# A hybrid encoder layer in float32: the weight tiles of the core's own tokens unsplit, in two column halves of TensorE

**Trace summary.** How to read it: one execution, slowest core, us unless ns; L and a number is a source line. 1 busy time by engine, 2 the same in 40 slices (tenths; PEclk the granted TensorE clock), 3 DMA queues, 4 the chain that set the end, 5 groups by cost and what they waited for, 6 DMA issues and landing times.

```text
span 1032.9 us, 14441 instructions; the slowest of 8 cores (1005.1 to 1032.9 us)
## 1 busy us (share of the span) xinstructions
PE 916.4 (89%) x4404; PEld 705.2 (68%) x4404; DVE 870.9 (84%) x1341; ACT 773.5 (75%) x1356; POOL 202.2 (20%) x166
## 2 busy tenths in 40 slices
PE   6989998999999989989998869999798889888885
PEld 5767776767776777767876659897695788433332
DVE  6999998879879898898867888865678999889887
ACT  6767776877867879779767858665668888878775
POOL 2323320312303122021025470100000331001000
PEclk9999999999999999999999978888778999999998
DMA  8988987887887888888899836569999999999995
GB/s 262 296 261 286 300 267 218 244 240 251 251 242 238 265 266 266 269 234 252 252 304 309 281 107 217 183 218 303 295 278 317 323 313 308 316 322 315 315 314 197
DMA packets 148972, 276.22 MB, mean 267 GB/s; under 512 B 16224, under 2 KB 20896, under 8 KB 148512
## 3 DMA queue, kind: packets, MB, share of 16 engines
q1 hardware_dynamic: 148752, 275.17, 86.3%
q10 hardware_dynamic: 144, 0.13, 0.1%
HBM read 274.19 MB, written 1.05 MB: 266 GB/s over the span
## 4 chain that ended last, share of the span: by engine, by line
PE 41%; DVE 26%; DMA 20%; ACT 6%; issue 4%; POOL 2%; SPq 0%; DVEq 0%; ACTq 0%; POOLq 0%
DVE w_lo L1003 15%; DMA w_raw<-w_out 9%; DMA w_raw<-w_in 9%; PE heavy L551 8%; PE heavy L552 7%; PE heavy L553 7%; PE light L510 7%; PE light L511 6%; DVE lo_more L1003 4%; ACT w_hi L751 3%; PE side L594 2%; POOL kT L1277 1%; DVE r_hl L1220 1%; DMA raw_more<-w_out 1%; DVE l_n L1131 1%
## 5 line engine op out<-in xcount | busy, mean ns | idle before, releaser
L1003 DVE TENSOR_TENSOR w_lo<-w_raw,w_hi 128x512 fp32r<-128x512 f32 x792 | 571.8, 769 | 124.5 <-ACT w_hi L751 119.3
L751 ACT CAST w_hi<-w_raw 128x512 fp32r<-128x512 f32 x792 | 470.2, 619 | 197.3 <-DMA w_raw<-w_in 124.8
L551 PE MATMUL heavy<-x_hl,w_hi 128*128 128x512 f32 (+1 forms) x512 | 189.8, 371 | 33.8 <-DVE w_lo L1003 31.0
L552 PE MATMUL heavy<-x_hl,w_hi 128*128 128x512 f32 (+1 forms) x512 | 181.1, 354 | 0.0
L553 PE MATMUL heavy<-x_hl,w_lo 128*128 128x512 f32 (+1 forms) x512 | 180.7, 353 | 0.0
L551 PEld LDWEIGHTS heavy<-x_hl,w_hi 128*128 128x128 f32 x512 | 97.4, 190 | 69.0 <-DVE w_lo L1003 56.3
L510 PE MATMUL light<-w_hi,x_hl 128*128 128x512 f32 x320 | 133.6, 418 | 11.8 <-DVE w_lo L1003 10.4
L511 PE MATMUL light<-w_lo,x_hl 128*128 128x512 f32 x320 | 125.4, 392 | 0.0
L552 PEld LDWEIGHTS heavy<-x_hl,w_hi 128*128 128x128 f32 x512 | 97.5, 190 | 11.9 <-issue 1.2
L553 PEld LDWEIGHTS heavy<-x_hl,w_lo 128*128 128x128 f32 x512 | 97.5, 190 | 11.0
L551 PE MATMUL heavy<-m_hl,w_hi 128*128 128x256 f32 x256 | 81.7, 319 | 6.7 <-DVE w_lo L1003 6.7
(11 more groups left out here) (240 smaller groups left out, 1489.3 us busy)
## 6 DMA issues: line engine op xcount, KB each, us to landing
w_raw<-w_in SPq DMA_DIRECT2D x576, 256.0 KB, 4.8
w_raw<-w_out SPq DMA_DIRECT2D x172, 256.0 KB, 9.3
w_raw<-w_mem SPq DMA_DIRECT2D x104, 256.0 KB, 5.8
raw_more<-w_out SPq DMA_DIRECT2D x84, 256.0 KB, 9.2
x_raw<-xT SPq DMA_DIRECT2D x15, 512.0 KB, 6.2
raw_more<-w_mem SPq DMA_DIRECT2D x24, 256.0 KB, 8.0
m_raw<-memT SPq DMA_DIRECT2D x8, 512.0 KB, 8.2
mrow<-mem_rows SPq DMA_DIRECT2D x8, 512.0 KB, 8.4
```

The costliest lines, as they stand in the source:

```text
L551: pe.matmul(acc, wh[:, c], u_hi, start=start and n % per == 0, stop=False, **check)
L552: pe.matmul(acc, wh[:, c], u_lo, start=False, stop=False, **check)
L751: act.copy(hi_of(u), raw_of(u)).then_inc(hi_ready, 1)
L1003: dve.tensor_tensor(lo_of(u), raw_of(u), f32(hi_of(u)), ALU.subtract).then_inc(lo_ready, 1)
```

**Starting point.**

- time, median of 3 runs: 1044.35 us (1040.28 to 1044.78)
- span of the profiled execution, slowest core: 1032.9 us
- PE busy: 916.4 us (89%)
- PEld busy: 705.2 us (68%)
- DVE busy: 870.9 us (84%)
- ACT busy: 773.5 us (75%)
- POOL busy: 202.2 us (20%)
- moved by DMA: 276.22 MB, mean 267 GB/s
- chain that ended last: PE 41%, DVE 26%, DMA 20%, ACT 6%

**Task.**

```python
u = rmsnorm(h, pre_g)
proj = u @ w_in          # q_att, k_att, v_att, x_lru, q_mem, z_att, z_lru, z_mem
y_att = windowed_gqa_sink(q_att, k_att, v_att, sink)          # window of +-128 tokens
xc = centred_depthwise_conv(x_lru, conv_w, conv_b)
y_lru = h_fwd + h_bwd                                         # two RG-LRU scans over all 512 tokens
kv = rmsnorm(mem, mem_g) @ w_mem_kv                           # km, vm
y_mem = memory_cross_attention(q_mem, km, vm)
y = concat([rmsnorm(y_att, g_att) * silu(z_att),
            rmsnorm(y_lru, g_lru) * silu(z_lru),
            rmsnorm(y_mem, g_mem) * silu(z_mem)])
return h + rmsnorm(y @ w_out, post_g)
```

**Patch.** A light tile is no longer split. It goes to TensorE as float32, against 64 stationary columns of unsplit tokens (`own_f`, `y_pk`, `r_f`), and its result goes to PSUM partitions 0 to 63 for even k and 64 to 127 for odd k. The two sums are added when the bank is read, as the sums of high and low parts were before. For the memory values (`L_MV`) the two halves hold the two heads instead of even and odd k. The low ring `w_lo` is now written for heavy tiles alone, the high ring has 4 slots, and the raw ring of the last stage 20 instead of 16. The copies that packed the own tokens again (`own_pk`) and the low parts of `y_pk` and of the rows of the memory values are gone; ScalarE writes `own_f` with each tile of x.

```diff
-RAW, RAW_OUT = 10, 16
-HI, HI_OUT = 8, 12
+RAW, RAW_OUT = 10, 20
+HI = 4
+HEAVY_UNITS = [u for u, entry in enumerate(ORDER) if entry[0] == "H"]
+HEAVY_INDEX = {u: n for n, u in enumerate(HEAVY_UNITS)}
...
             def light(u, b, k):
-                bank = light_bank(b)
+                bank, w = light_bank(b), raw_of(u)
+                pe.wait_ge(raw_in[ring_slot(u, RAW, RAW_OUT)], 16 * fill_of[u])
                 if L_MV <= b < L_OUT:
 
-                    pe.wait_ge(r_lod, k + 1)
+                    pe.wait_ge(r_held, k + 1)
                     for e in range(2):
-                        rows, c = r_hl[:, k % R_RING, 2 * (b - L_MV) + e, :, :], slice(e * N_MEM, (e + 1) * N_MEM)
-                        pe.matmul(bank[:, c], rows, hi_of(u)[:, c], start=(k == 0 and e == 0), stop=False,
-                                  skip_group_check=True)
-                        mm = pe.matmul(bank[:, c], rows, lo_of(u)[:, c], start=False, stop=(k == KT - 1),
-                                       skip_group_check=True)
+                        c = slice(e * N_MEM, (e + 1) * N_MEM)
+                        mm = pe.matmul(bank[e * OWN:(e + 1) * OWN, c], r_f[:, k % R_RING, 2 * (b - L_MV) + e, :], w[:, c],
+                                       start=(k == 0), stop=(k == KT - 1))
                     return mm
                 if b >= L_OUT:
-                    rows = y_pk[:, k, :, :]
+                    rows = y_pk[:, k, :]
                     if k % 8 == 0:
-                        pe.wait_ge(y_lod, GROUPS_READY[k // 8])
-                elif b >= OWN_PK_FROM:
-                    rows = own_pk[:, k, :, :]
-                    if k == 0:
-                        pe.wait_ge(own_copied, 4)
+                        pe.wait_ge(y_packed, GROUPS_READY[k // 8])
                 else:
-                    rows = x_hl[:, k, OWN_CHUNK, :, :]
-                pe.matmul(bank[:, :], rows, hi_of(u), start=(k == 0), stop=False)
-                return pe.matmul(bank[:, :], rows, lo_of(u), start=False, stop=(k == KT - 1))
+                    rows = own_f[:, k, :]
+                    if b < 3:
+                        pe.wait_ge(x_owned, k + 1)
+                half = k % 2 * OWN
+                return pe.matmul(bank[half:half + OWN, :], rows, w, start=(k < 2), stop=(k >= KT - 2))
...
             def split(u):
                 act.wait_ge(raw_in[ring_slot(u, RAW, RAW_OUT)], 16 * fill_of[u])
-                after(act, unit_done, free_count(u, HI, HI_OUT))
+                n = HEAVY_INDEX[u]
+                if n >= HI:
+                    act.wait_ge(unit_done, HEAVY_UNITS[n - HI] + 1)
                 act.copy(hi_of(u), raw_of(u)).then_inc(hi_ready, 1)
...
             for u in range(N):
-                split(u)
+                if u in HEAVY_INDEX:
+                    split(u)
...
             def split(u):
-                dve.wait_ge(hi_ready, u + 1)
+                dve.wait_ge(hi_ready, HEAVY_INDEX[u] + 1)
                 dve.tensor_tensor(lo_of(u), raw_of(u), f32(hi_of(u)), ALU.subtract).then_inc(lo_ready, 1)
```

More of the change, by code:

```diff
@@ L145 @@
 X_FREE_AT = X_FREE // 2
-OWN_PK_FROM = 11
 RMS_AT = 58
@@ L151 @@
 LRU_AT = [LRU1_AT + 5 + 18 * t for t in range(4)] + [K_AT + 3 + 19 * t for t in range(4)]
-OWN_AT_SLOT = LRU_AT[-1] + 17
 M_RMS_AT = MEM_AT + 9
@@ L215, in hymba @@
         mrow_lo = at(mrow_at, "mrow_lo", [P, MROWS, 2, BW], F32R)
-        raw_more_at = R.now
         raw_more = R("raw_more", [P, RAW_OUT - RAW, BW])
-        lo_more = at(raw_more_at, "lo_more", [P, RAW_OUT - RAW, BW], F32R)
-        hi_more = R("hi_more", [P, HI_OUT - HI, BW], F32R)
         o_pk = R("o_pk", [P, HEADS, P])
@@ L223, in hymba @@
         R = Region(base + X_BYTES // 2, base + X_BYTES)
-        y_pk = R("y_pk", [P, KT, 2, OWN], F32R)
+        y_at = R.now
+        y_pk = R("y_pk", [P, KT, OWN])
+        R.now = y_at + KT * 2 * OWN * 4
         y_rows = R("y_rows", [P, HEADS, P])
@@ L230, in hymba @@
         v_rows = R("v_rows", [P, 3, BW])
-        r_hl = at(qT_at, "r_hl", [P, R_RING, MEM_HEADS, 2, OWN], F32R)
-        assert used["r_hl"] <= R.now
+        r_f = at(qT_at, "r_f", [P, R_RING, MEM_HEADS, OWN])
+        assert used["r_f"] <= R.now
         km_at = R.now
@@ L243, in hymba @@
         pairsum = R("pairsum", [P, P])
-        Y = Region(base + X_BYTES // 2, used["y_pk"])
+        Y = Region(y_at, y_at + KT * 2 * OWN * 4)
         mask = Y("mask", [P, KEYS])
@@ L256, in hymba @@
         w_hi = R("w_hi", [P, HI, BW], F32R)
+        own_f = R("own_f", [P, KT, OWN])
         par = R("par", [P, N_PAR])
@@ L290, in hymba @@
         own_sq = at(used["x_acc"], "own_sq", [P, 2, OWN])
-        own_pk = at(xc_at, "own_pk", [P, KT, 2, OWN], F32R)
-        assert used["own_pk"] <= R.now
         xo_pk = at(xc_at, "xo_pk", [P, HEADS, P])
@@ L315, in hymba @@
         mrow_in = [sem(f"mrow_in{c}") for c in range(MROWS)]
-        mrow_hid, mrow_lod, r_done, r_hid, r_lod = (sem(n) for n in ("mrow_hid", "mrow_lod", "r_done", "r_hid", "r_lod"))
+        mrow_hid, mrow_lod, r_done, r_held = (sem(n) for n in ("mrow_hid", "mrow_lod", "r_done", "r_held"))
         decay_dve, decay_act = sem("decay_dve"), sem("decay_act")
@@ L321, in hymba @@
             sem(n) for n in ("l_sq", "l_reset", "l_neg", "l_mult", "l_ix", "l_b", "l_scan", "l_y"))
-        own_copied = sem("own_copied")
+        x_owned = sem("x_owned")
         rope_in, k_swapped, k_roped, q_roped = (sem(n) for n in ("rope_in", "k_swapped", "k_roped", "q_roped"))
@@ L329, in hymba @@
         y_sq, y_total, y_root, y_rstd, y_gated = (sem(n) for n in ("y_sq", "y_total", "y_root", "y_rstd", "y_gated"))
-        y_turned, y_hid, y_lod = sem("y_turned"), sem("y_hid"), sem("y_lod")
+        y_turned, y_packed = sem("y_turned"), sem("y_packed")
         yl_turned, yl_held = sem("yl_turned"), sem("yl_held")
@@ L363, in lo_of @@
             s = ring_slot(u, RAW, RAW_OUT)
-            return w_lo[:, s, :] if s < RAW else lo_more[:, s - RAW, :]
+            return w_lo[:, s, :]
         def hi_of(u):
-            s = ring_slot(u, HI, HI_OUT)
-            return w_hi[:, s, :] if s < HI else hi_more[:, s - HI, :]
+            return w_hi[:, HEAVY_INDEX[u] % HI, :]
         def free_count(u, few, many):
@@ L429, in x_load @@
                 after(sp, x_lod, 2 * (p - 1))
+                after(sp, x_owned, 2 * (p - 1))
                 after(sp, x_squared, p - 1)
@@ L459, in _ @@
                         sp.wait_ge(unit_done, X_LOW_FREE)
-                        sp.wait_ge(own_copied, 4)
                     sp.dma_start(m_raw[:, 4 * q:4 * q + 4, 1, :], memT[q]).then_inc(m_in[q], 16)
@@ L676, in mem_attention @@
                     pe.wait_ge(km_out, 8)
-                    pe.wait_ge(y_lod, 1)
+                    pe.wait_ge(y_packed, 1)
                     pe.wait_ge(y_held, HP)
@@ L699, in mem_attention @@
                     pe.wait_ge(mrow_lod, k // 4 + 1)
-                    after(pe, r_lod, k - 2)
+                    after(pe, r_held, k - 2)
                     o, c = H[1 + k % 3][:, 0:N_MEM], slice(k % 4 * P, (k % 4 + 1) * P)
@@ L709, in _ @@
             for u, (kind, b, k) in enumerate(ORDER):
-                pe.wait_ge(lo_ready, u + 1)
                 if kind == "H":
+                    pe.wait_ge(lo_ready, HEAVY_INDEX[u] + 1)
                     mm = heavy(u, b, k)
                 else:
-                    if b < 3:
-                        pe.wait_ge(x_lod, k + 1)
                     if k == 0 and b >= 3:
@@ L720, in _ @@
                         elif L_OUT + 3 <= b < L_OUT + 6:
-                            pe.wait_ge(r_lod, KT)
+                            pe.wait_ge(r_held, KT)
                         elif L_MV <= b < L_OUT:
                             pe.wait_ge(y_root, 2)
-                            pe.wait_ge(y_lod, 3)
+                            pe.wait_ge(y_packed, 3)
                         else:
@@ L762, in x_part @@
                                    scale=column("pre", 2 * p + kk)).then_inc(x_hid, 1)
+                    act.activation(own_f[:, 2 * p + kk, :], x_raw[:, p % 2, kk, OWN_AT:OWN_AT + OWN], ACT.Copy,
+                                   scale=column("pre", 2 * p + kk)).then_inc(x_owned, 1)
                 if tiles[-1] == 1:
@@ L785, in light_evac @@
                 after(act, light_out, b)
+                if L_MV <= b < L_OUT:
+                    for odd in range(2):
+                        act.copy(light_rows(b)[odd * OWN:(odd + 1) * OWN, 0, :], light_bank(b)[0:OWN, odd * P:(odd + 1) * P])\
+                           .then_inc(light_half, 1)
+                    return
                 for odd in range(2):
@@ L883, in gate @@
                             k = 2 * lo + 8 * j
-                            act.copy(y_pk[:, k:k + 8, 0, :], bank[:, :].rearrange("p (k t) -> p k t", t=OWN))\
-                               .then_inc(y_hid, 1)
+                            act.copy(y_pk[:, k:k + 8, :], bank[:, :].rearrange("p (k t) -> p k t", t=OWN))\
```

(9 more changed lines are left out.)

**After the run.** The kernel now needs 1.0% more time.

The changed kernel took 1051.58 us (median of 7 runs), the kernel before 1042.68 us in the runs beside it; the ratio is 1.0102, with a 95% interval of 1.0054 to 1.015. It is slower by about 1%. In some runs of the kernels, here and in the experiments, one die ran at a lower clock and the time was longer; these are left out of every ratio and comparison.

What follows compares the result with a forecast made beforehand. TensorE was taken to pace the kernel to about 760 us, then the DMA. TensorE's added work (300 instead of 217 us, plus 40) uses up 120 us of waits; the tail saves 10: 1038 us, 8 in 10 between 1006 and 1138.

Steps and rivals of the forecast that it cites:

- the strongest way to the other side: Light tiles' column halves do not overlap: TensorE's need grows from about 811 to 1123 us, time some 1140 us; a third.
- The 0.43 us of a float32 record: Light tiles on TensorE: each float32 tile takes two records of 0.43 us, 0.86 us in all, against 0.45 us before.
- DMA-bound rest of 0.84 us per tile: Behind the heavy tiles, about 288 light tiles are bound by the DMA at 0.84 us each, whatever TensorE does.
- TensorE's extra work: Among the heavy tiles: 480 light tiles take some 300 us instead of 217, and mode changes add 40 us.
- the 120 us or so in which TensorE waited for splits: Among the heavy tiles: TensorE's waits for splits, 120 us or so, are used up by its added work.
- one record time more than a run has tiles: Between two heavy tiles, n alternating light tiles take (n + 1) x 0.43 us; 480 tiles come to some 300 us.
- The changes of mode were taken at 0.1 us each way: On TensorE, changing between full array and halves costs an estimated 0.1 us each way, adding 40 us.
- The tail's 10 us: In the DMA-bound light tiles at the end, the deeper ring and missing split latency save some 10 us.

**Why the prediction missed.**

The prediction gave 1038 us, slightly faster. The kernel took 1051.58 us, 1.0102 of before. In what follows the head is the part up to tile 670, where heavy tiles (needed by all tokens) and light tiles (needed by the core's own 64 tokens) are mixed, and the tail is the rest, light tiles alone.

**The main cause.** The change takes the splitting of the 768 light tiles from VectorE and ScalarE and pays on TensorE. Before TensorE reaches the last 290 tiles, the payment is larger than the relief. With the split gone and TensorE's former work kept (two one-pass matmuls over the full array per light tile, the real products left out), that stretch took 710.1 us; before it took 763.8 us, with the change 791.5 us. So the relief is 54 us and the price 81 us. In the rest the DMA is full on both sides (share 0.99 at 312 and 313 GB/s), and nothing that the engines save can show: 248 and 246 us.

**What the price is made of.** Two float32 tiles in the two column halves take 0.86 us together, hardly less than the 2 x 0.45 us of before, so even a perfect pairing gains next to nothing. Three tiles take as long as four, 1.86 us against 1.87 us, and a single one as long as two, 1.01 us up to the next heavy matmul in either case. In three of the six heavy blocks nearly every gap between heavy tiles held three light tiles or one. When the order was shifted to even numbers, and the half chosen in the first block so that both get the same number, the kernel took 1013.99 us, 0.9797 of before; the head fell from 791.5 to 751.5 us: about 40 of the 81 us were the empty halves, some 5 of them 18 changes of mode fewer. (By the ratios the gain is 3% of the kernel, some 32 us; the two traces were not taken side by side.) The rest is mostly the changes between the full array and the halves: with heavy tiles in pairs, 76 changes fewer, TensorE was 28 us less busy, 0.37 us for each, and 168 of them at 0.30 to 0.37 us are 50 to 62 us. In the last block of the head they are nearly the whole loss: its runs are mostly of two tiles, so that both halves are filled, yet TensorE's busy time there grew by 12 us (86.9 to 98.5 us, the median of the eight cores), its idle time stayed at 8 us, and 32 changes at 0.3 us are 10 us. The Trainium skill says on the page "TensorEngine Tiling (Array Packing)", section "Tiling Modes", that changing the tiling mode drains TensorE; this trace agrees, with 0.32 instead of 0.23 us from the last heavy start to the first light one, and 0.34 instead of 0.23 us for the first heavy matmul behind a run. A heavy matmul that TensorE had waited for took the same 0.34 us in the kernel before (66.64 to 66.98 us).

**What held.** That the halves might not overlap was named as the strongest way to the other side, at some 1140 us. They do overlap: with nearly all tiles in one half the kernel took 1184.88 us. The Trainium skill says in the same section, "Tiling Modes" of "TensorEngine Tiling (Array Packing)", that different tiles of the array can run in parallel; the records agree, two of them starting 0.01 us apart. The 0.43 us of a float32 record and the DMA-bound rest of 0.84 us per tile also held.

**Where the sum failed.** The prediction let TensorE's extra work use up the 120 us or so in which TensorE waited for splits, so that the head would end where it did. The extra work was not underestimated. The light tiles were taken at one record time more than a run has tiles, some 300 us, which is not how runs pass: they take the records of their fuller half, 580 x 0.43 = 249 us. The changes of mode were taken at 0.1 us each way, which no row of the kernel before shows; the trace has 0.30 us for both ways, and 186 of them are some 56 us instead of 40. Together that is about 305 us where the prediction had 340 us, 123 us more than the 217 us that it gave the kernel before. What failed is the waits to be used up. By the windows TensorE was idle for 70 us of the head on the slowest core, not 120 us; about 116 us (1032.9 - 916.4) is the idle time of the whole kernel, and 38 us of it lie in the tail. And part of the 70 us did not go: after the change it still waited 21.0 us for the low parts of heavy tiles. A low part can only be made when its weights have arrived, and the chain of work that ended last goes through such arrivals: transfers of `w_in` and of the memory weights are 6.3% and 4.4% of its way through the head. The waits of TensorE in the head, before and then after:

```profile
PE heavy L551 <- DVE w_lo L1003: 37.8, 38, 8.3
PE light L510 <- DVE w_lo L1003: 17.4, 20, 4.5
```

```profile
PE heavy L544 <- DVE w_lo L999: 21.0, 17, 7.8
PE light L504 <- DMA w_raw<-w_out: 4.5, 1, 4.5
```

TensorE's busy time in the head grew by 62 us (705 to 767 us by the windows, on the slowest core of each run) and its idle time shrank by 41 us, from 70 to 29 us. The difference, 21 us, is the loss of the head there. On the median core TensorE's busy time grew by 70 us (695 to 764 us) and its idle time shrank by 40 us (68 to 28 us). So the prediction had both terms too large, 123 us of extra work where 62 to 70 us came and 120 us of waits where 40 us went, and that the time came out only 1.3% above the forecast is in part luck: the one error hid most of the other.

**The tail's 10 us.** The prediction credited some 10 us to the deeper ring and to the missing split latency behind tile 670. The tail took 248 us before and 246 us after. That term was mis-sized by 8 us: at a share of 0.99 there was no time to give back.

**Why only 1%.** The typical core lost more, 1012.6 to 1037.4 us from the start to the last tile. The metric is the slowest core, and in the profiled runs the cores before lay between 1005.1 and 1032.9 us, after between 1045.2 and 1050.6 us, 18 us more for the slowest. The slowest core before ran at a granted clock of 0.84 and 0.79 in the two stages from 573 to 775 us, which took 203 us there and 188 us on a core with 0.91 and 0.98; after, the same stages had 1.00 and 0.97 on the slowest core. So a part of the loss was covered by a clock that stayed up. No run here tells why it did. The other part is the choice of the run: the times are about 2 us above the longest span (1052.45 us for the 1050.6 us after), so the execution of before that was profiled took about 1035 us, less than any of its seven runs beside the change (1037.85 to 1046.64 us). The 28 us of the head are therefore more than the loss of a usual run.

**What to carry to other kernels.**

When work moves from one engine to another, price it where the receiver is already full: here TensorE was busy for 95% of a stage before the change, and 550 us less on VectorE bought 54 us even with TensorE's work left as it was. Two column halves are filled by pairs, so count the larger half of every run and not the tiles, and keep runs even and long, as each change of mode costs too. A stretch with the DMA at a share of 0.99 gives nothing back for a faster engine, however much it is relieved.

**What the runs showed that was not expected.**

The two halves do not keep to program order. In the first stage a run is, in the program, one tile for a light bank, one for the side bank, both in the same half, and then one for the other light bank in the other half. In the trace the four records of the two light banks come first, from 61.13 us on, and the two of the side bank start at 62.04 us. The run is through after 1.86 us, four record times, where strict order would need five. So it is in every run of three of that stage, on all eight cores: a tile that waited for its half did not hold up a later tile of the other.

The granted clock stayed at 1.00 or near it through nearly the whole changed kernel (0.99 on the mean of every core), where the kernel before had 0.95 to 0.98. TensorE was busy for 96% of the span instead of 89%. The float32 matmuls in halves are not what it takes: with one-pass matmuls over the full array and the splits gone it was 0.98 to 0.99, at 91% busy. What both have is less idle time of TensorE in the head; no run here separates it from the rest.
